# Decay sums of the delta rule: triangular matmuls on TensorE in place of rows broadcast by DMA

## The diff under test

The store and the broadcast read of the sums go away, and with them the fourth summing matmul with its weights, the transpose and two copies on ScalarE. GpSimd now makes, for each block of tokens and each head, a matrix of 128x128: the mask `gt` (one where the row is beyond the column) times the block's g by row. TensorE multiplies it with the triangular mask `le`, one 128x128 matmul in float32 for each head and block, 32 in all, into PSUM banks 4 and 5, right behind the key products of the same pair of blocks; the result is the sum of g between the two tokens. ScalarE takes the exponential from PSUM, and GpSimd multiplies it with `le` to clear the upper half, before VectorE uses it. In TensorE's stream the new waits are for GpSimd's matrix and for the exponential two blocks back.

```diff
@@ -222,9 +222,6 @@
     qk_gain = Region(r.at).take("qk_gain", [P, 2, QK])
     expT = [None, None] + [r.take(f"expT{j}", [P, BANK]) for j in (2, 3)]
     bigs = r.take("bigs", [P, CHUNK])
-    from_half = expT[3][:, 0:P]
-    log_col = expT[3][:, P:2 * P]
-    log_row = expT[3][:, 2 * P:3 * P]
     assert r.at <= SBUF_END, r.at - SBUF_END
 
     r = Region(R3)
...
@@ -344,8 +341,8 @@
         head_loaded = [sem(f"head_loaded{b}") for b in range(2)]
 
 
-        mid_pe = Steps(sem("mid_pe"), ["cols", "decays", "log_row", "pool0", "pool1"])
-        mid_act = Steps(sem("mid_act"), ["exp_abs", "exp_alog", "exp_b", "ln", "kr_sq", "decays", "log_col", "log_row", "pool0", "pool1"])
+        mid_pe = Steps(sem("mid_pe"), ["cols", "decays", "pool0", "pool1"])
+        mid_act = Steps(sem("mid_act"), ["exp_abs", "exp_alog", "exp_b", "ln", "kr_sq", "decays", "pool0", "pool1"])
         mid_dve = Steps(sem("mid_dve"), ["positions", "abs", "one_plus", "g"])
 
         mla_front, mla_sq, mla_ms, mla_pow = sem("mla_front"), sem("mla_sq"), sem("mla_ms"), sem("mla_pow")
...
@@ -362,11 +359,9 @@
         filled, zeros_kept = sem("filled"), sem("zeros_kept")
         kch_loaded = [sem(f"kch_loaded{b}") for b in range(4)]
         gtg_ready = sem("gtg_ready")
-        logs_weights = sem("log_sums_weights")
-        logs_kept, kk_done = sem("log_sums_kept"), sem("kk_done")
-        logs_loaded = [sem(f"log_rows_loaded{b}") for b in range(2)]
+        decay_summed, kk_done = sem("decay_summed"), sem("kk_done")
         key_ss, key_inv, key_len = sem("key_ss"), sem("key_inv"), sem("key_len")
-        decay_exp = sem("decay_exp")
+        decay_exp, decay_masked = sem("decay_exp"), sem("decay_masked")
         a_ready = sem("a_ready")
         prep_kept = [sem(f"prep_kept{b}") for b in range(2)]
         u_loaded, n_solved, n_kept = sem("u_loaded"), sem("n_solved"), sem("n_kept")
...
@@ -705,13 +700,6 @@
                     sp.dma_start(kch[c % 4][:, :, :], qkv_d[4:8, :, c * P:(c + 1) * P].rearrange("h p n -> p h n")).then_inc(
                         kch_loaded[c % 4], 16)
 
-            def load_logs(pair):
-                for c in pair:
-                    if c >= 2:
-                        sp.wait_ge(decay_exp, c - 1)
-                    sp.dma_start(gtg[c % 2][:, :, :].rearrange("p h n -> p (h n)"), logs_d[c].partition_broadcast(P)).then_inc(
-                        logs_loaded[c % 2], 16)
-
             def keep_prep(c):
                 sp.wait_ge(a_ready, c + 1)
                 b = c % 2
...
@@ -737,12 +725,7 @@
                     keep_qk(BACK_AT[m - QK_LAG])
                 if done + 3 in PREP_AT and done + 3 != M_GATE:
                     load_keys(PREP_AT[done + 3])
-                    if done + 3 == M_PREP:
-                        sp.wait_ge(logs_kept, 16)
-                        load_logs(PREP_AT[M_PREP])
                 if done + 2 in PREP_AT:
-                    if done + 3 in PREP_AT:
-                        load_logs(PREP_AT[done + 3])
                     for c in PREP_AT[done + 2]:
                         keep_prep(c)
                 if m == M_QKV:
...
@@ -752,9 +735,6 @@
                                      zeros[:, :, :].rearrange("p h n -> p (h n)")).then_inc(zeros_kept, 16)
                     rows_of_zeros = zeros[:, :, :].rearrange("p h n -> p (h n)")
                     sp.dma_start(mask_d[:, :], rows_of_zeros[0:MASK_ROWS, :]).then_inc(zeros_kept, 16)
-                if m == M_QKV + 5:
-                    sp.wait_ge(mid_act.sem, mid_act.after("log_row"))
-                    sp.dma_start(logs_d.rearrange("t (h n) -> (t h) n", n=P), log_row[0:TT * GDN_HEADS, :]).then_inc(logs_kept, 16)
                 if m == M_QKV + 2:
                     sp.wait_ge(zeros_kept, 16 * (TT // 2 + 1))
                     sp.dma_start(mask_flat[0:SEQ].rearrange("(a n) -> a n", n=P), ones[0:TT, :]).then_inc(zeros_kept, 16)
...
@@ -1056,11 +1036,6 @@
 
 
             pool.memset(zeros[:, :, :], 0.0).then_inc(filled, 1)
-            pool.memset(log_col, 0.0)
-            link(pool.memset(from_half, 1.0))
-            link(pool.affine_select(out=from_half, in_=from_half, compare_op=ALU.is_ge, fill=0.0, base=BLOCK - 1,
-                                    pattern=[[0, P]], channel_multiplier=-1))
-            pool.tensor_tensor(from_half, le[:, :], from_half, ALU.subtract).then_inc(logs_weights, 1)
             for l, s in enumerate(LEVELS):
                 blocks = masks[:, l, :].rearrange("p (b u) -> p b u", u=2 * s)
                 link(pool.memset(masks[:, l, :], 0.0))
...
@@ -1080,18 +1055,19 @@
                 pool.tensor_tensor(mla_sc[t % 2][:, 24:32], mla_sc[t % 2][:, 16:24], half_neg[:, 0:8],
                                    ALU.pow).then_inc(mla_pow, 1)
 
-            pool.wait_ge(mid_act.sem, mid_act.after("log_row"))
-            link(pool.tensor_scalar(gt[:, :], le[:, :], 1.0, BIG, ALU.subtract, ALU.mult))
+            pool.wait_ge(mla_front, TT)
+            pool.wait_ge(mid_dve.sem, mid_dve.after("g"))
             for pair in PREP_AT.values():
                 for c in pair:
-                    pool.wait_ge(logs_loaded[c % 2], 16 * (c // 2 + 1))
-                    link(pool.tensor_tensor(gtg[c % 2][:, :, :], gtg[c % 2][:, :, :],
-                                            per_head(log_col[:, c * GDN_HEADS:(c + 1) * GDN_HEADS]), ALU.subtract))
-                    pool.tensor_tensor(gtg[c % 2][:, :, :], gtg[c % 2][:, :, :], heads_of(gt), ALU.add).then_inc(gtg_ready, 1)
+                    if c >= 2:
+                        pool.wait_ge(decay_summed, c - 1)
+                    pool.tensor_tensor(gtg[c % 2][:, :, :], heads_of(gt), per_head(g_log[:, c, :]), ALU.mult).then_inc(gtg_ready, 1)
                 for c in pair:
                     pool.wait_ge(key_ss, c + 1)
                     pool.tensor_tensor(k_len[:, c, :], k_ss[c % 2][:, 0, :], half_pos[:, 0:4], ALU.pow).then_inc(key_len, 1)
-            pool.wait_ge(gtg_ready, TT)
+                for c in pair:
+                    pool.wait_ge(decay_exp, c + 1)
+                    pool.tensor_tensor(pE[c % 2][:, :, :], pE[c % 2][:, :, :], heads_of(le), ALU.mult).then_inc(decay_masked, 1)
             pool.tensor_copy(ident_r[:, :], ident[:, :]).then_inc(filled, 1)
             pool.wait_ge(raw_used, M_GATE + 2)
             link(pool.memset(n_base[:, :, :], 0.0))
...
@@ -1285,11 +1261,6 @@
                     act.wait_ge(mid_pe.sem, mid_pe.after("decays"))
                     act.activation(decays[:, :, :, :].rearrange("p a t h -> p (a t h)"),
                                    ps[:, 6, 0:3 * TT * GDN_HEADS], ACT.Exp).then_inc(mid_act.sem, 1)
-                    act.wait_ge(logs_weights, 1)
-                    act.activation(log_col[:, 0:TT * GDN_HEADS], ps[:, 6, 3 * 32:4 * 32], ACT.Copy).then_inc(mid_act.sem, 1)
-                if m == M_SMALL + 3:
-                    act.wait_ge(mid_pe.sem, mid_pe.after("log_row"))
-                    act.activation(log_row[0:TT * GDN_HEADS, :], ps[0:TT * GDN_HEADS, 6, P:2 * P], ACT.Copy).then_inc(mid_act.sem, 1)
 
             def mla_square(t):
                 b = t % 2
...
@@ -1317,10 +1288,10 @@
 
             def prep_exp(c):
                 b = c % 2
-                act.wait_ge(gtg_ready, c + 1)
+                act.wait_ge(decay_summed, c + 1)
                 if c >= 2:
                     act.wait_ge(prep_kept[b], PREP_DMAS * 16 * (c // 2))
-                act.activation(flat(pE[b]), flat(gtg[b]), ACT.Exp).then_inc(decay_exp, 1)
+                act.activation(flat(pE[b]), ps[:, 4 + b, :], ACT.Exp).then_inc(decay_exp, 1)
 
             def low_row(g, h):
                 act.wait_ge(mp.sem, mp.after(f"mr{g}", h))
...
@@ -1766,7 +1737,7 @@
 
             def key_products(c):
                 b = c % 2
-                dve.wait_ge(decay_exp, c + 1)
+                dve.wait_ge(decay_masked, c + 1)
                 dve.wait_ge(key_inv, c + 1)
                 if c >= 2:
                     dve.wait_ge(prep_kept[b], PREP_DMAS * 16 * (c // 2))
...
@@ -2174,23 +2145,16 @@
                 if m == M_SMALL + 2:
 
                     pe.wait_ge(mid_dve.sem, mid_dve.after("g"))
-                    pe.wait_ge(logs_weights, 1)
-                    for j, tri in enumerate((le[:, :], gt[:, :], ones[:, :], from_half)):
-                        last = pe.matmul(ps[:, 6, j * 32:(j + 1) * 32], tri,
+                    for j, tri in enumerate((le, gt, ones)):
+                        last = pe.matmul(ps[:, 6, j * 32:(j + 1) * 32], tri[:, :],
                                          g_log[:, :, :].rearrange("p t h -> p (t h)"), start=True, stop=True)
                     last.then_inc(mid_pe.sem, 1)
-                if m == M_SMALL + 3:
-                    pe.wait_ge(mid_act.sem, mid_act.after("log_col"))
-                    pe.transpose(ps[:, 6, P:2 * P], log_col, ident[:, :]).then_inc(mid_pe.sem, 1)
-
             def mla_front_of(t):
                 b = t % 2
                 if t == 0:
```

(17 more changed lines are left out.)

## The computation

```python
g = jnp.cumsum(g.reshape(b, n, CHUNK, h).transpose(0, 1, 3, 2), axis=-1)
causal = idx[:, None] >= idx[None, :]
diff = g[..., :, None] - g[..., None, :]
decay = jnp.where(causal, jnp.exp(jnp.where(causal, diff, 0.0)), 0.0)
a_low = jnp.where(strict, jnp.einsum('bnhcd,bnhed->bnhce', k_beta, k) * decay, 0.0)
...
attn_intra = jnp.einsum('bnhcd,bnhed->bnhce', q, k) * decay
```

## Baseline

| what | before |
|---|---|
| median of 3 runs | 1224.1 us |
| lowest and highest | 1220.84 and 1224.83 us |
| the profiled execution's own time | 1224.1 us |
| its span in the trace | 1222.3 us |
| TensorE (PE) busy | 1203.0 us (98%) |
| VectorE (DVE) busy | 809.7 us (66%) |
| ScalarE (ACT) busy | 447.0 us (37%) |
| GpSimd (POOL) busy | 397.6 us (33%) |
| granted TensorE clock over the span | 0.998 |

### One profiled run, no edit

The page is one execution under the profiler, slowest core; times in us unless marked ns, Lnnn a source line. Parts: engine busy times, 40 slices in busy tenths (PEclk is TensorE's granted clock), DMA queues, the critical chain, the costliest instruction groups (busy, mean ns, idle before and its releaser), DMA issues.

```text
span 1222.3 us, 16782 instructions
## 1 busy us (share of the span) xinstructions
PE 1203.0 (98%) x6225; PEld 989.2 (81%) x6225; DVE 809.7 (66%) x1235; ACT 447.0 (37%) x730; POOL 397.6 (33%) x363
## 2 busy tenths in 40 slices
PE   8999999999999999999999999999999999999998
PEld 7887777887788888888788888888888887888877
DVE  6537777898567764445756656565565688777686
ACT  6322322442334232244533333333333353435242
POOL 6001111540112221015736656675565446000000
PEclk9999999999999999999999999999999999999999
DMA  8311344672842310324147465644674369565544
GB/s 251 96 36 35 104 128 123 194 230 79 259 121 75 92 53 1 121 103 128 46 138 232 164 207 181 215 171 139 223 289 151 100 211 308 165 199 168 173 127 169
DMA packets 191779, 183.54 MB, mean 150 GB/s; under 512 B 19853, under 2 KB 148227, under 8 KB 191698
## 3 DMA queue, kind: packets, MB, share of 16 engines
q1 hardware_dynamic: 191574, 182.43, 47.2%
q10 hardware_dynamic: 124, 0.04, 0.0%
HBM read 125.70 MB, written 55.68 MB: 148 GB/s over the span
## 4 chain that ended last, share of the span: by engine, by line
PE 90%; DVE 5%; ACT 1%; issue 1%; POOL 1%; DMA 1%; DVEq 0%; POOLq 0%; ACTq 0%
PE ps L2522 33%; PE ps L2126 18%; PE ps L2527 14%; PE ps L2432 5%; PE ps L2295 3%; PE ps L2393 3%; PE ps L2405 3%; PE ps L2102 1%; DVE wop_lo L1989 1%; DVE xop L1973 1%; PE ps L2300 1%; PE ps L2237 1%; PE ps L2197 1%; PE ps L2093 1%; DMA wd_raw<-in_w_down 1%
## 5 line engine op out<-in xcount | busy, mean ns | idle before, releaser
L2522 PE MATMUL ps<-xop,wop_hi 128*128 128x512 f32 x1232 | 381.4, 391 | 1.7 <-DVE wop_lo L1989 1.0
L2522 PEld LDWEIGHTS ps<-xop,wop_hi 128*128 128x128 f32 x1232 | 230.7, 188 | 52.8 <-DVE wop_lo L1989 2.3
L2522 PE MATMUL ps<-xop,wop_lo 128*128 128x512 f32 x616 | 240.4, 390 | 0.0
L2527 PE MATMUL ps<-dop,wop_hi 128*128 128x512 f32 x440 | 136.9, 392 | 3.6 <-DVE x L2071 3.4
L2522 PEld LDWEIGHTS ps<-xop,wop_lo 128*128 128x128 f32 x616 | 115.6, 188 | 24.9
L1989 DVE TENSOR_TENSOR wop_lo<-w_sumS,wop_hi 128x512 fp32r<-128x512 f32 (+1 forms) x104 | 85.7, 827 | 69.2 <-ACT wop_hi L1462 69.2
L1989 DVE TENSOR_TENSOR wop_lo<-w_pair,wop_hi 128x512 fp32r<-128x512 f32 (+1 forms) x76 | 86.1, 1134 | 37.2 <-ACT wop_hi L1462 37.2
L2126 PE MATMUL ps<-act_hi,w_hi 128*128 128x512 f32 x320 | 104.0, 406 | 0.0
L2071 DVE TENSOR_TENSOR x<-x,ps 128x512 f32<-128x512 f32 x112 | 76.6, 684 | 39.2 <-PE ps L2527 39.0
L2527 PEld LDWEIGHTS ps<-dop,wop_hi 128*128 128x128 f32 x440 | 81.9, 188 | 24.2 <-DVE wop_lo L1989 4.2
L2126 PE MATMUL ps<-act_lo,w_hi 128*128 128x512 f32 x320 | 98.7, 390 | 0.0
(11 more groups left out here) (338 smaller groups left out, 2166.1 us busy)
## 6 DMA issues: line engine op xcount, KB each, us to landing
w_pair<-in_w_gate_up SPq DMA_DIRECT2D x44, 512.0 KB, 5.2
hidden<-up SPq DMA_DIRECT2D x22, 512.0 KB, 3.0
wd_rows<-in_w_down SPq DMA_DIRECT2D x22, 512.0 KB, 5.2
raw<-in_w_in SPq DMA_DIRECT2D x21, 512.0 KB, 4.5
wd_raw<-down_sums SPq DMA_DIRECT2D x12, 768.0 KB, 8.3
down_sums<-wd_rows SPq DMA_DIRECT2D x33, 256.0 KB, 2.6
wd_raw<-in_w_down SPq DMA_DIRECT2D x9, 768.0 KB, 8.0
qkv_kept<-qkv_st SPq DMA_DIRECT2D x12, 512.0 KB, 5.3
```

The lines of the kernel that those rows point to most:

```text
L2522: last = pe.matmul(ps[:, bank, :].rearrange("p (t n) -> p t n", n=P), w[:, k, :], a[:, k, :, :], start=(p in ("P1", "P2", "P7") and k == 0 ...
L2527: last = pe.matmul(ps[:, bank, :], w[:, k, :], a[:, k, :], start=(p in ("P1", "P2", "P7") and k == 0 and w is wop_hi[s] and a is hi), stop ...
```

## A guess before measuring

The prediction took TensorE to bound the kernel where the change acts: 7.1 us of added matmuls, less 0.2 us and about 0.2 us saved, summed to +6.7 us and a forecast of 1230.8 us, range 1227.6 to 1234.0 us.

## Timing with the edit

The kernel now needs 0.64% more time.

| | before | after |
|---|---|---|
| median | 1221.33 us (6 runs, 1219.33 to 1224.83) | 1229.55 us (6 runs, 1227.81 to 1232.88) |
| ratio | | 1.0064, 95% interval 1.0051 to 1.0078 |
| span of the profiled execution | 1222.3 us | 1227.4 us |
| TensorE busy | 1203.0 us | 1208.9 us |

The account below looks back on a forecast made before the run.

Parts of the forecast that it names:

- TensorE's own work: Behind the key products: 32 added float32 matmuls, eight per pair of blocks at 1.78 us, add 7.1 us to TensorE's stream.
- The path over ScalarE, GpSimd and VectorE: From the first pair's sums to VectorE's first product: starts near 230.2 instead of 228.69 us, 1.5 us later, but should hide.
- some 9 us to spare: At the split of the weights behind VectorE's first product: ended at 233.8 us, its TensorE product starts near 243 us.
- ScalarE's table load: Behind the first pair's sums, done about 226.9 us: the load takes 1.28 us ahead of an exponential of 0.6 us.
- The length of the mask: GpSimd's mask behind the exponential, ahead of VectorE's first product: takes 1.3 us.
- The Silu: On ScalarE behind the exponential: comes some 6 us later, with half a product of slack.
- The savings of 0.4 us on TensorE: One small summing matmul removed gives 0.2 us, a removed transpose about 0.2 us more.
- The way to no change: TensorE's idle time around the attention's first exponentials shrinks and runs fall low: 1220.8 + 6.7 - 1.5 = 1226.0 us.
- The removed DMA traffic: The DMA broadcast that goes away held TensorE up nowhere, so it gives nothing back.

## Review

### Why the prediction was right in the time, and where a step of it missed

The prediction said slower, 1230.8 us with a range of 1227.6 to 1234.0; measured were 1229.55 us, 7.8 us more than before by the ratio (6.2 to 9.5). The close hit is in part luck. The forecast was 6.7 us on top of 1224.1 us, the median of three executions that was known then; with six executions the old kernel's median is 1221.33 us. A base too high by 2.8 us and a cost too low by 1.1 us partly cancel. And the path that was summed is not the one that set the end of the stretch, as follows.

"The stretch" below is TensorE's time from the first key products to the pool product behind the row maxima. It took 70.42 us in the old kernel and 79.00 us with the change, 8.58 us more.

**The main cause: two paths, each of which is enough.** The first is TensorE's own work. The change adds 32 float32 matmuls of 128x128 to an engine that is busy without a gap while the tile products run. Eight of them take 1.78 us, the four pairs of blocks 7.1 us. With these matmuls alone added to the old kernel, their results not used, the stretch grew by 7.14 us and the kernel took 1.0075 times as long (1.0051 to 1.0099). The prediction had this term from the key products, eight matmuls of the same form, and it held to a tenth of a microsecond. The second is VectorE's round of work for each tile, which GpSimd's new mask makes longer. With the mask alone added to the old kernel, behind the key lengths, and no matmul at all, the stretch grew by 6.82 us and the kernel took 1.0054 times as long (1.0039 to 1.0068). In the change VectorE's path is the longer one and sets the end: with three quarters of the matmuls taken out the stretch stayed at 8.54 us more, and the kernel at 1.0060; of 5.3 us of TensorE's work nothing came back but waits. With all the matmuls kept and the mask put ahead of the lengths, the stretch grew by 7.15 us, TensorE's own work again. Only with both, a quarter of the matmuls and the mask ahead, did it fall to 1.98 us more and the kernel to 0.9999 (0.9988 to 1.0009). The costs of the two paths do not add; the longer one counts.

**The path over ScalarE, GpSimd and VectorE does not hide, and this step failed.** The prediction let VectorE's first product start at 230.2 us, 1.5 us later than before, and saw some 9 us to spare behind it. It started at 231.91, 3.2 us later, and three terms were off:

- ScalarE's table load was counted behind the sums, 1.28 us. It ran from 220.77 to 222.05 us, while ScalarE had yet to wait for the sums, and cost nothing. The exponentials (0.6 us each) were ready at 226.75 and 227.65 us.
- The order of GpSimd's work was not looked at, 2.0 us. The length of the mask was right (1.27 us), but the change puts the masks behind two key lengths, which take 1.01 us each and themselves wait for VectorE. GpSimd even stood idle for 0.93 us ahead of the second length with an exponential ready, and masked at 230.59. VectorE waits 2.0 us for it in each of four rounds.
- VectorE came to the key products 1.2 us late already. Two of its operations on 128x4 elements took 0.92 and 1.08 us beside GpSimd's first matrices, and 0.29 and 0.22 us in the old kernel.

So VectorE's round becomes 16.15 us where 13.3 were before and TensorE's is 14.47. The slack was counted once, for the split of the weights, though the lateness grows with each round. It is paid where TensorE next needs VectorE's result at once, at the row maxima behind the last tile, where the slack in the old kernel was not 9 us: VectorE had waited there for 1.38 us, and its result was ready 2.1 us before TensorE needed it. TensorE lost 1.27 us there. With the masks ahead of the lengths, and all else as in the change, this wait was gone.

**The Silu came later than before, and cost nothing**, as forecast: it started at 228.96 us instead of 224.94, 4.0 us later where some 6 were expected, and TensorE waited for ScalarE nowhere in the stretch.

**Part of VectorE's longer round is the two engines at work together.** VectorE's product with the key's factor, both inputs in SBUF, took 1.04 us beside GpSimd's mask and 0.69 us in the old kernel; the split of the weights took 2.06 us beside GpSimd's next matrices, and 1.22 us with GpSimd nearly idle. The old kernel has the same pair: 2.02 us beside GpSimd's subtractions in the first round and 1.22 us in the later ones with GpSimd idle. The product just before it, with one input in PSUM, stayed at 0.69 us. The Trainium skill, page "SBUF — State Buffer", section "SBUF: two separate sides", says that a VectorE operation with two SBUF inputs and a GpSimd operation that reads SBUF exclude each other on a shared port pair for a whole instruction. The trace agrees in which of the large operations are stretched. How much they are stretched differs: 0.35 us here, less than a whole mask of 1.27 us, but with the masks ahead of the lengths an operation of VectorE on 128x4 elements that takes 0.17 us took up to 1.27 us beside a mask. What decides the size of a collision was not tried.

**The savings of 0.4 us on TensorE did not arrive, and this step failed too.** The prediction took off a small summing matmul and a transpose. The trace shows them gone: the first long run of matmuls began 0.24 us later than in the old kernel (28.88 against 28.64 us), and the tile products ahead of the attention's first projections ended 0.13 us sooner (104.83 against 104.96), which together is the forecast 0.4 us. But those projections began at 106.24 us, where they had begun at 106.23: a wait ahead of them took 1.41 us instead of 1.27. The profile shows no releaser for it; by the code they wait for means that VectorE makes, and VectorE ended these at 106.14 us, 106.13 in the old kernel. The step that failed is that TensorE was taken to bound the kernel there: work taken away ahead of a wait gave nothing.

**The way to no change did not come.** The prediction's strongest way out was that the idle time of TensorE around the attention's first exponentials shrinks. It is 1.07 us in the old kernel and 1.07 us with the change: the exponential that ends it waits for a matmul of the same stretch and moves with TensorE.

**The removed DMA traffic gave nothing**, as forecast. The stretch grew by 7.15 us without the broadcast (all of the change, masks ahead) and by 7.14 us with it (the old kernel with the matmuls alone added). The DMA share from 240 to 260 us fell from 0.93 to 0.70 and no time went with it.

### What to carry to other kernels

Work put on an engine without gaps costs at least its full duration, read from a group of the same form in the profile; whether taking it away again gives anything depends on the next longest path. So work out every other engine's round, with the order of its instructions and the waits in it, and compare the rounds, not single slacks. An engine whose round is longer than the bottleneck's falls behind a little more with each round, and the bill comes at the first place that needs it. The old kernel was close to this already: VectorE's round was 13.3 us and TensorE's 12.68, and after four rounds VectorE had a little time to spare left. When two paths are of like length, undoing either alone shows nearly no gain; only the four combinations show what each costs. Compare such traces from the entry of the stretch that the change touches: here the executions differed by up to 1.1 us ahead of it, more than the effect of one edit.

### What the runs showed of the hardware

- A small operation on GpSimd is not cheap beside a large one: the power of 128x4 elements took 1.01 us, the multiplication of 128x512 elements 1.28 us.
- VectorE operations on 128x4 elements took 0.92 and 1.08 us while GpSimd made its matrices, and 0.29 and 0.22 us in the old kernel. A tiny operation can pay as much for running beside GpSimd as a large one.
- The granted clock of TensorE had short dips from 1.00 to 0.50, that is from the 2.4 to the 1.2 GHz level, for some 3 to 7 us. In the attention's part right behind the tile products, windows of 5 us show 0.82 and 0.83 in the old kernel, 0.50 and 0.83 (320 to 330 us) in the old kernel with the matmuls added, 0.66 in the change with the masks ahead, and 1.00 in the change itself. (The old kernel with the matmuls added has a second one at 480 to 490 us.) TensorE had stood for 1.07 us shortly ahead of each of these three; but it stood as long at the same place in the profiled executions without a dip. In the old kernel with the mask alone a dip lies inside the tile products, right behind a wait of 1.86 us, and the change with a quarter of the matmuls has a wait of 1.87 us there and no dip. So a stand of one to two microseconds does not decide it, and what starts a dip was not tried.
- In 28 runs of the old kernel, the six at a mean clock of 1.000 took 1219.5 to 1222.4 us, and the seven at 0.995 to 0.996 took 1224.9 to 1226.4 us. That is most of the scatter, and as large as half of the effect.
